# Moving the first w_out splits into attention and redistributing TensorE's filler products

## What was changed

The first two parts of w_out are split within the attention stage of each layer (next_low and next_high, one split per step of the pipeline, from steps 13 and 12 on) instead of one part in turn_mixed and one in out_project. turn_mixed before ab_out still splits part 0. Two fillers are removed: 4 products in transpose_groups (before the second block's "ab" attention) and 6 in small_products (each layer). The filler in finish_conv_and_gate grows from 5 products to 26, and waits for the first tanh before it starts.

```diff
--- before.py
+++ after.py
@@ -226,15 +226,13 @@
 
         next_key = {"ab_out": "cd_in", "cd_in": "cd_out", ("ffn", DEPTH - 1): "ab_in"}
         for layer in range(DEPTH):
-            next_key["w_out", layer] = ("ffn", layer)
+            next_key["w_out", layer], next_key["mix", layer] = ("ffn", layer), ("w_out", layer)
             if layer:
                 next_key["ffn", layer - 1] = ("w_in", layer)
         next_key["w_out", DEPTH - 1], next_key[CTX_GLU] = CTX_GLU, ("ffn", DEPTH - 1)
 
-        TURN_AHEAD = [("w_out", layer) for layer in range(DEPTH)] + ["ab_out"]
-
         def split_own(split, engine, key, q):
-            if q >= (1 if key in TURN_AHEAD else AHEAD if key in next_key.values() else 0):
+            if q >= (1 if key == "ab_out" else AHEAD if key in next_key.values() else 0):
                 split(engine, key, q)
 
         def split_ahead(split, engine, key):
@@ -597,7 +595,6 @@
                     if burst_bank < len(groups):
                         pe.wait_ge((copied0, copied1)[burst_bank % 2], burst_bank // 2 + 1)
                     adapt_products(pe, key, 0, burst_bank)
-                    keep_busy(burst_bank + 1, 4)
 
                 @block.vector
                 def _(dve):
@@ -1352,7 +1349,19 @@
                         units.append(causal_unit(
                             mqT[:, h, :], mkT[:, h, :], [mla_v[:, t, h * HD:(h + 1) * HD] for t in range(TT)],
                             causal, plain_weigh(NSA_H * HD + h * HD, (0, 1))))
-                    attend(units, (probs, probsT, nmax, total, inverse))
+                    def next_low(_):
+                        yield from (None,) * 13
+                        for q in range(AHEAD):
+                            split_lo(nc.vector, ("w_out", layer), q)
+                            yield
+
+                    def next_high(_):
+                        yield from (None,) * 12
+                        for q in range(AHEAD):
+                            split_hi(nc.scalar, ("w_out", layer), q)
+                            yield
+
+                    attend(units, (probs, probsT, nmax, total, inverse), next_low, next_high)
 
 
                 pos_i = local.enter_context(nc.sbuf_tensor("pos_i", [P, TT], I32))
@@ -1444,7 +1453,7 @@
                         ctx_hidden = [sb2(n, [P, KC, SEQ], F32R) for n in ("c_hi", "c_lo")] if last else None
                         with scope(layer) as sb3:
                             turned_y = [sb3(n, [P, KC, SEQ], F32R) for n in ("y_hi", "y_lo")]
-                            turn_mixed(turned_y, TT, ("w_out", layer))
+                            turn_mixed(turned_y, TT)
                             out_project(("w_out", layer), turned_y, (0, 1), None, ctx_hidden,
                                         sb3("c_whole", [P, 2, SEQ]) if last else None)
                         hidden = [sb2(n, [P, KC, SEQ], F32R) for n in ("f_hi", "f_lo")]
@@ -1739,7 +1748,6 @@
                     pe.wait_ge(cmp_ready, 1)
 
                     pe.sem_inc(half_used, 3)
-                    keep_busy(1, 6)
 
                 @block.vector
                 def _(dve):
@@ -2027,7 +2035,7 @@
                     nc.gpsimd.tensor_tensor(rstd[:, 0:NR], rstd[:, 0:NR], minus_half[:, 0:NR],
                                             ALU.pow).then_inc(rstd_ready, 1)
 
-        def turn_mixed(turned_y, T, key):
+        def turn_mixed(turned_y, T, key=None):
 
             hi, lo = turned_y
             per = 4 // T
@@ -2053,7 +2061,7 @@
                         act.wait_ge(turned, g + 1)
                         nc.scalar.copy(hi[:, g * per:(g + 1) * per, 0:T * P],
                                        banks[:, g, :].rearrange("p (k s) -> p k s", k=per)).then_inc(high_ready, 1)
-                        if g == 0:
+                        if key is not None and g == 0:
                             split_hi(act, key, 0)
 
                 @block.vector
@@ -2725,7 +2733,8 @@
                         pe.wait_ge(kept, j + 1)
                         mm = turn_conditions(cd_rows[:, j, :], banks[:, 7, 16 * (j + 1):16 * (j + 2)])
                     mm.then_inc(turned, 1)
-                    keep_busy(4, 5)
+                    pe.wait_ge(tanh_y_ready, 1)
+                    keep_busy(4, 26)
 
                 @block.scalar
                 def _(act):
```

## The computation

```python
for l in range(DEPTH):                       # DEPTH = 2
    h = rms_norm(x, ln1_gain[l])
    proj = h @ w_in[l]                       # 2866 columns
    ...
    o_nsa = nsa_mixer(...)                   # compressed, selected and window attention, 6 heads
    o_mla = mla_mixer(...)                   # causal attention on latents, 5 heads
    o_ret = retention_mixer(...)             # retention, 5 heads
    mixed = jnp.concatenate([o_nsa, o_mla, o_ret], axis=-1)
    x = x + mixed @ w_out[l]
    h = rms_norm(x, ln2_gain[l])
    x = x + jnp.square(jax.nn.relu(h @ w_up[l])) @ w_down[l]
```

## Where the time went without the edit

| | |
|---|---|
| median of 3 runs | 1189.55 us (1188.72 to 1190.19) |
| profiled execution, own time | 1190.19 us |
| its span in the trace | 1188.4 us |
| mean granted TensorE clock | 0.986 |
| PE / PEld busy | 1125.0 us (95%) / 968.6 us (82%) |
| DVE busy | 761.9 us (64%) |
| ACT busy | 549.6 us (46%) |
| POOL busy | 42.2 us (4%) |
| DMA | 182.86 MB, mean 154 GB/s |

### Profiler output for the unedited kernel

One profiled execution on the slowest core, in us unless ns is written; L12 is line 12 of the kernel. 1 busy time (PEld: TensorE's weight loads), 2 busy tenths in 40 slices (PEclk: granted clock), 3 DMA queues, 4 the chain that ended last, 5 costly groups with the idle time before them and its releaser, 6 DMA issues. The chain is left out here.

```text
span 1188.4 us, 18529 instructions
## 1 busy us (share of the span) xinstructions
PE 1125.0 (95%) x7196; PEld 968.6 (82%) x7196; DVE 761.9 (64%) x1452; ACT 549.6 (46%) x967; POOL 42.2 (4%) x51
## 2 busy tenths in 40 slices
PE   7999999999999998989999999899989899999996
PEld 6877879899887877879999898888958788988865
DVE  4575656655555475676888887699656645743474
ACT  4543745544444443755444444536457332633371
POOL 1000000000000000000000000100300000000000
PEclk9999999999999999999999999999989899999998
DMA  9548045565564557045465565332370521664001
GB/s 344 204 157 333 4 142 152 173 208 178 177 210 150 181 192 259 2 142 197 157 202 191 165 207 178 99 117 89 130 264 13 217 97 62 110 256 131 12 2 53
DMA packets 51643, 182.86 MB, mean 154 GB/s; under 512 B 17636, under 2 KB 30308, under 8 KB 31972
## 3 DMA queue, kind: packets, MB, share of 16 engines
q1 hardware_dynamic: 51556, 181.68, 45.7%
HBM read 178.78 MB, written 2.89 MB: 153 GB/s over the span
## 5 line engine op out<-in xcount | busy, mean ns | idle before, releaser
L220 DVE TENSOR_TENSOR w_lo<-ring,w_hi 128x1024 fp32r<-128x1024 f32 x264 | 322.2, 1223 | 243.1 <-ACT w_hi L214 240.4
L214 ACT CAST w_hi<-ring 128x1024 fp32r<-128x1024 f32 x264 | 275.3, 1051 | 346.4 <-PE banks L253 333.2
L253 PE MATMUL banks<-f_hi,w_hi 128*128 128x256 f32 x512 | 144.0, 281 | 0.5 <-DVE f_lo L417 0.5
L253 PE MATMUL banks<-f_hi,w_lo 128*128 128x256 f32 x512 | 143.8, 281 | 0.0
L253 PE MATMUL banks<-f_lo,w_hi 128*128 128x256 f32 x512 | 143.8, 281 | 0.0
L253 PE MATMUL banks<-w_hi,u_hi 128*128 128x512 f32 x256 | 101.2, 395 | 0.0
L253 PE MATMUL banks<-w_lo,u_hi 128*128 128x512 f32 x256 | 101.1, 395 | 0.0
L253 PE MATMUL banks<-w_hi,u_lo 128*128 128x512 f32 x256 | 101.1, 395 | 0.0
L253 PEld LDWEIGHTS banks<-f_hi,w_hi 128*128 128x128 f32 x512 | 96.4, 188 | 1.3 <-DVE f_lo L417 0.8
L253 PEld LDWEIGHTS banks<-f_lo,w_hi 128*128 128x128 f32 x512 | 96.5, 188 | 0.6
L253 PEld LDWEIGHTS banks<-f_hi,w_lo 128*128 128x128 f32 x512 | 96.5, 188 | 0.0
(11 more groups left out here) (387 smaller groups left out, 2280.5 us busy)
## 6 DMA issues: line engine op xcount, KB each, us to landing
ring<-in_w_up SPq DMA_DIRECT2D x32, 1024.0 KB, 5.1
ring<-in_w_down SPq DMA_DIRECT2D x32, 1024.0 KB, 5.1
ring<-in_w_in SPq DMA_DIRECT2D x24, 1024.0 KB, 5.2
ring<-in_ab_ada SPq DMA_DIRECT2D x12, 1024.0 KB, 5.2
ring<-in_cd_ada SPq DMA_DIRECT2D x12, 1024.0 KB, 5.5
ring<-in_cd_in SPq DMA_DIRECT2D x12, 1024.0 KB, 7.7
ring<-in_w_out SPq DMA_DIRECT2D x8, 1024.0 KB, 7.2
ring<-in_ab_in SPq DMA_DIRECT2D x16, 512.0 KB, 4.8
```

The lines of the kernel that those rows point to most:

```text
L214: nc.scalar.copy(w_hi[:, n % PARTS, :], part_source(key, q)).then_inc(hi_ready, 1)
L220: nc.vector.tensor_tensor(w_lo[:, n % PARTS, :], part_source(key, q), w_hi[:, n % PARTS, :].bitcast(F32), ALU.subtract).then_inc(part_read ...
L253: mm = nc.tensor.matmul(dst, a, b, start=first_one and i == 0, stop=last_one and i == 2, skip_group_check=shares_bank)
```

## Measured

New time over old: 1.0143, so slower.

The changed kernel takes 1207.05 us (1205.96 to 1207.67), the kernel before 1189.87 us in the same comparison: a ratio of 1.0143, with a 95% interval of 1.0126 to 1.0161. It is 17.2 us slower, far outside the range that was forecast. Its profiled execution took 1205.75 us with a span of 1204.0 us, and the mean granted clock fell from 0.986 to 0.975.

What follows compares the result with a forecast made beforehand. With TensorE busy 95% of the span, stage ends and short chains were to decide. Terms -1.2 - 0.4 + 1.5 + 4.7 gave +4.6 us, taken as +4.0 us: 1193.5 us, range 1188.5 to 1197.5 us.

Steps and rivals of the forecast that it cites:

- the price of TensorE's clock: Whole kernel: 1.5 us expected for clock lost behind removed fillers; no clock loss charged in the first block's attention.
- new clock losses everywhere else: Behind small_products and before the second block's attention: longer idle times may cost clock, 1.5 us as an expectation.
- The charge for attention: First block's attention: two casts and two subtractions delay row maxima; with about 1 us slack, 2.4 us added per layer.
- The turning of the mixed rows: Stage before w_out, each layer: removing part 0's split from VectorE's closing chain saves about 1.4 us.
- The clock at w_out: Start of w_out, each layer: idle shrinks from 2.92 to about 1.5 us; if the clock drop disappears, 1.6 us return.
- The short fillers: End of small_products: removal returns 0.4 us over two layers; there and before the second block's attention, clock may cost 1.5 us.
- The long filler: End of finish_conv_and_gate: TensorE ends later, +5.9 us; transposes behind it at 2.4 GHz save 1.2 us; net +4.7 us.

## Looking back

### Why the prediction was wrong

The prediction was right that the kernel becomes slower, and wrong in size: +4 us forecast, 1188.5 to 1197.5 us as range, +17.2 us measured. The step that failed is the price of TensorE's clock: the prediction charged attention 2.4 us per layer for the splits and nothing for the clock there, and it measured 5.5 and 5.2 us; for new clock losses everywhere else it charged 1.5 us, and the stage behind small_products alone took 6.4 us.

**The main cause.** The largest share, 10.6 us of the 15.6 us between the two traces, is the first block's attention, into which the splits of the first two parts of w_out were moved. Their two subtractions of 1.22 us stand on VectorE between row maxima. TensorE then runs dry for 1.01 us in each layer's attention, and the clock falls to 0.50 (1.2 GHz) for all that follows, to the end of the turning of the mixed rows. With the splits moved alone the kernel took 1195.8 us against 1190.1 us; with ten filler instructions in that pause and nothing else changed, 1186.1 us against 1189.3 us. So the clock behind the pause cost 9.6 us in the attention and turning stages of the two traces (9.0 us by the medians, each against the kernel before beside it), and the splits without it are a gain of 0.26%. Why the clock falls behind this pause is not shown: pauses of 1.56 and 1.09 us at the start of the same stage leave it at 1.00.

VectorE takes its instructions in order: in the trace the next unit's reciprocal starts 0.21 us behind the subtraction, and none overtakes it. The Trainium skill, page "TensorE: Matmul & The Clock Gate", section "Architectural detail: the array is 16× 32×32, not 1× 128×128", says that ScalarE and VectorE are strict FIFO; the trace agrees.

**The charge for attention, 2.4 us per layer, for two casts and two subtractions among its units.** As the cost of the delayed chain its size was met, 2.1 and 2.4 us where the clock was held, but partly by chance. It is about both subtractions in full (2 x 1.23 us), though the prediction grants a slack of about 1 us before an exponential, where its rows show 0.77 us before a copy; and in the trace of the kernel with the splits moved alone the first split cost TensorE 0.1 us and the second 1.55 us up to the end of the pause. As the cost of the stage it was wrong: 5.5 and 5.2 us in the changed kernel. The prediction asked how long the chain gets, and not what the pause in the chain does to the engine that had kept its clock through this stage.

**The turning of the mixed rows, -1.4 us.** The prediction said that this stage, in which TensorE transposes the mixed rows, gets shorter by the split of one weight part, since VectorE's last work ends it. The critical work did leave the stage: with the clock held it shrank by 1.48 us, from 5.97 to 4.49 us. In the changed kernel it took 6.01 and 6.48 us, since its 16 transpositions ran 3.64 us instead of 1.94 us at a clock of 0.50. The gain was there and was eaten.

**The clock at w_out, -1.6 us.** The prediction said that TensorE's idle time ahead of w_out falls from 2.92 to 1.5 us, and that 1.6 us return if the low clock behind it goes. Right in size: -1.56 and -1.58 us. In the changed kernel the idle time was 0.71 us, as the transpositions and the filler behind them ran on into it at half clock; with the clock held it was 1.44 us, and no low clock followed.

**The short fillers (6 products at the end of small_products, 4 ahead of the second block's attention).** The prediction said that their removal gives back 0.4 us, and that was right (small_products took 19.39 instead of 19.57 us in each layer). The clock loss was foreseen as a possibility and priced at 1.5 us for all places together. It was 3.15 and 3.23 us in the two stages behind small_products, 6.4 us in all: 2.36 us idle instead of 0.81 us, then the clock at 0.50 and 12 products in 2.77 us instead of 1.52 us. Not all of it is the fillers': taking them out made the kernel 0.37% slower alone (0.14% to 0.61%), and putting them back into the changed kernel gave 4.1 to 4.7 us, with the clock still falling in layer 1. Pricing a likely event of 3 us per layer as an average of 1.5 us for the kernel was the second half of the same failed step. The filler ahead of the second block's attention was never taken out by itself; a clock of 0.50 for 6.8 us early in that stage was there before the change and after it.

**The long filler, +4.7 us net.** The prediction said that 26 filler products instead of 5 at the end of finish_conv_and_gate make TensorE the last engine there, and that the transpositions behind them get some of that back. Right in mechanism and nearly in size: the stage grew by 5.5 us, the next shrank by 1.2 us, and alone it made the kernel 4.1 us slower (1194.1 us). With this edit alone TensorE's filler ended 6.4 us after VectorE's last instruction. It did raise the clock of the transpositions behind it, which took 3.68 us instead of 5.71 us, but that stage is set by VectorE's subtractions and could return only 1.2 us.

**What stays open.** By the medians the three parts cost 5.7, 3.4 and 4.1 us singly, 13.1 us in sum, and 17.2 us together; by the ratios they cost 0.61%, 0.37% and 0.38%, 1.36% in sum, and 1.43% together. Each carries 2 to 3 us of uncertainty, so no run shows that they cost more together than apart. The kernel before itself ran between 1185.2 and 1194.2 us, a spread that goes with the clock (0.990 in its fastest run, 0.982 in its slowest), and the drops stand at different places in different traces. In the trace of the kernel with the long filler alone, the stage behind small_products, whose code and filler were those of before, took 17.81 us instead of 16.21 us. The Trainium skill, page "TensorE: Matmul & The Clock Gate", section "What's actually happening", says that the monitor's windows run free of the kernel and do not reset when it starts; that fits these equal stages of unequal length, and no run here tests it. Why the changed kernel meets the longer drop behind small_products in both layers was not settled.

### What to carry to other kernels

Before work is moved into the slack of another stage, ask whether it makes TensorE pause there, and price the pause with the clock that may fall behind it: here a pause of 1.01 us cost 4.8 us per layer through the clock, against 2.1 to 2.4 us for the delay itself, while pauses of 1.56 and 1.09 us earlier in the same stage cost no clock. The place matters as much as the work: the same splits behind the last row maximum left the kernel at 1190.0 us instead of 1195.8 us. A filler pays where it fills a pause and ends before the stage's slowest engine; five products in the right pause of each layer brought 9.0 to 9.7 us, 21 more where TensorE then ended the stage alone cost 4.1 us. Fillers are part of the schedule: when a chain moves, look again for the pauses, and read the granted clock behind each.

### What the runs showed of the hardware that was not expected

With the splits moved into attention and all fillers in place, a pause of 1.01 us there was followed by a low clock from 145 to 153 us and on through the next stage, although TensorE was counted busy for all of those 8 us; the same stage with that pause filled kept 1.00 throughout, though TensorE was busy for only 5.04 of 6.00 us near its end. Pauses of 1.56 and 1.09 us at the head of the stage were followed by a full clock in every trace. In finish_conv_and_gate of the kernel before, TensorE idled 1.73 us and later ran products of four columns, and the clock fell to 0.50 while it was counted busy. So the busy share of a stretch did not tell its clock, and the digits of the granted clock had to be read for themselves.
